# Two attention mixers: q and k of heads 4 to 7 projected ahead of v of heads 0 to 3, and the attention's items two slots later and closer together

## The chip, the cores and the metric

The kernel runs on one core of a Trainium2 chip. The time is device time of one execution, in microseconds (us); of several executions the median is given. The clock of TensorE is granted at one of two levels, 1.2 or 2.4 GHz, and the profile lists it as a share of full speed.

## What is computed

A transformer block with an mLSTM branch (the first block), then two layers of a second block, all for 256 rows (two tiles of 128, r = 0 and 1) and a width of 1024. The change is in the mixers of the second block's two layers, which are called mixer 0 and mixer 1 here. Cut to them, with 12 heads of 64, or 6 pairs of heads, and 4 memory heads:

```python
proj = rmsnorm(x, mix_norm[i]) @ w_in[i]           # 1024 -> 2560
q_s, k_s, v_s, q_m = split(proj, [768, 1536, 2304])
k_m, v_m = split(rmsnorm(mem, mem_norm[i]) @ w_mem_kv[i], 2)
q_m, k_m = rmsnorm per head
o_m = memory_attention(q_m, k_m, v_m)
if i == 0:   # mixer 0: 12 heads, q and k normed per head, relative bias
    o_s = chunked_rel_attention(q, k, v, a_rel_bias)
else:        # mixer 1: q, k normed and rotated; softmax minus lam times softmax
    q, k = apply_rope(q, cos, sin), apply_rope(k, cos, sin)
    o_s = rmsnorm(diff_attention(q, k, v, lam), b_subln) * (1 - lambda_init)
x = x + concat([o_s, o_m]) @ w_out[i]
```

Before and behind each mixer stands a gated feed-forward layer. All large products are made of three matmuls on split operands (high times high, low times high, high times low part), so each weight is split once by ScalarE (whi, the high part) and once by VectorE (wlo, the rest).

## The kernel before

Weights stream in units of 1 MB through three buffers. SyncE issues their DMA in one fixed order and refills a buffer when VectorE has split what was in it (lo_done). A mixer's projections are six pairs of units, s = 0 to 5: s = 0 is k and v of the memory, s = 1 to 5 are the 2560 columns of w_in in steps of 512. The columns are put in another order on the host by Z_ORDER, in blocks of 256: the blocks 0 to 2 are q, 3 to 5 k, 6 to 8 v (each for heads 0 to 3, 4 to 7 and 8 to 11) and 9 is the memory's q. Before, s = 1 holds q and k of heads 0 to 3, s = 2 v of heads 0 to 3 and the memory's q, s = 3 q and k of heads 4 to 7, s = 4 those of heads 8 to 11, s = 5 the other v.

The order of all work in a mixer is written out by hand in SLOTS = 60 slots. In slot h, TensorE does a quarter of a pair of units (dense(h), six matmuls of 512 columns; s = h // 8, r = h % 4 // 2), or, from slot 48, of the output product. Behind it come the small pieces that the tables name, in the order scores, product with v, turn, turn of heads, turn of an output:

- S_AT lists the slots of the scores of the 16 items of attention, T_AT (two slots later) those of the turn of their weights, V_AT (three slots later) those of the product with v. Four items make a group: heads 0 to 3 (kind R in mixer 0, D in mixer 1), the memory's attention (X), heads 4 to 7, heads 8 to 11. Items 0 and 1 of a group have r = 0, items 2 and 3 r = 1.
- HEAD_TURNS lists the slots in which q or k of a group is turned (L1972), copied by ScalarE (L820) and by VectorE (L1378, its low part).
- A tile n = 2s + r of the projections is done in slot 8s + 5 or 8s + 7. There ScalarE squares it for its norm (L594) and copies it out (L812). VectorE sums the squares one slot later (head_sum, L914), GpSimd makes the reciprocal roots (L446, L449), VectorE scales q and k with them in slots 8s + 9 and 8s + 10 (head_scale, L1397). In mixer 1 VectorE also rotates a tile of q and k, in the slot of its sum (rotated, L975 to L983, four operations).

ScalarE, VectorE and GpSimd work through the same slots in order, each its own queue. In slot h, ScalarE does first the exponentials of an item whose scores stand in slot h - 1 (L604), then a half of a unit's split (L540, in two of four slots), then the copy of an item's turn (L617), the tile, the heads. VectorE does the heads' rest, the sum, the scaling, the scores of an item (mask and maximum, L1020, or L1005 and L1007 for kind X), the rotation, half a split (L1368, in two of four slots), and the combination of the two softmaxes in mixer 1 (combine, L1034 to L1038).

The waits between them: scores of an item wait for sc_read of the item before, since they share two banks of PSUM (for a memory item: for its exponentials, which read the bank directly). A turn waits for the exponentials, in mixer 1 for the combination, and for the copy of the turn before it. A product with v waits for the copy of its turn and for v's tile (stream_evac, L1742), which in the first group is tile 4 + r before.

Of the kernel before, what the change touches and what calls it, by code (L numbers as in the profile page):

```python
# [87 lines left out]
SLOTS = 60  # L88
Z_ORDER = (0, 3, 6, 9, 1, 4, 2, 5, 7, 8)
Z_Q, Z_K, Z_V = (0, 768, 1024, 1536), (256, None, 1280, 1792), (512, None, 2048, 2304)  # L90
OUT_ROWS = (0, 3, 1, 2)
DENSE_BANKS = (2, 3, 6, 4, 5, 6, 4, 5, 6, 4, 5, 6)
S_AT = (25, 27, 29, 31, 33, 35, 37, 39, 43, 44, 46, 47, 48, 49, 50, 51)
T_AT, V_AT = tuple(h + 2 for h in S_AT), tuple(h + 3 for h in S_AT)
HEAD_TURNS = {16: (1, "k"), 21: (0, "k"), 23: (0, "q"), 26: (1, "q"), 36: (2, "k"), 38: (2, "q"), 44: (3, "k"), 46: (3, "q")}
HEAD_COUNT = {h: n for n, h in enumerate(sorted(HEAD_TURNS))}
# [3 lines left out]
E0 = (2, 12)  # L100
# [3 lines left out]
def tile_event(L, n):  # L104

    return n + (1 if L == 1 and n >= 8 else 0)
# [38 lines left out]
def build(nc, t, out):  # L145
# [7 lines left out]
    with ExitStack() as ctx:  # L153
# [261 lines left out]
        def _(pool):  # L415
# [90 lines left out]
            for L in range(2):  # L506
# [9 lines left out]
                for n in range(10):  # L516
                    e = e0 + tile_event(L, n)
                    if n == 8 and L == 1:
                        head_norm(e0 + SUB_EVENT[0], 4, 2 * HD)
                    if n in (4, 5):  # L520
                        query_norm(e, n - 4)
                    else:
                        head_norm(e, MH if n < 2 else 8, HD)
# [8 lines left out]
        def _(act):  # L532
# [260 lines left out]
            for L in range(2):  # L793
# [4 lines left out]
                def tile_out(k):  # L798
# [9 lines left out]
                    if s < 5:  # L808
                        v = slice(0, MW) if s == 0 else slice(256, 512) if s == 2 else slice(0, 512)
                        head_square(e0 + tile_event(L, k), src[:, v], v.stop - v.start, row)  # L810
# [57 lines left out]
        def _(dve):  # L868
# [116 lines left out]
            def scores(i):  # L985
# [18 lines left out]
                if kind == "X":  # L1004
                    link(dve.tensor_reduce(nmax[:, col], s, AX_X, ALU.max, negate=True))  # L1005
                    dve.wait_ge(hrs_ready, E0[L] + tile_event(L, 4 + r) + 1)
                    dve.tensor_tensor(nmax[:, col], nmax[:, col], qmr[:, MH * r + 2 * a:MH * r + 2 * a + 2], ALU.mult)\  # L1007
                        .then_inc(sc_read, 1)
                    return
# [349 lines left out]
            for L in range(2):  # L1359
# [78 lines left out]
                for h in range(SLOTS):  # L1438
# [6 lines left out]
                    if 0 <= h - 1 < 40 and (h - 1) % 8 in (5, 7):  # L1445
                        k = 2 * ((h - 1) // 8) + ((h - 1) % 8 == 7)
                        head_sum(e0 + tile_event(L, k), MH if k // 2 in (0, 2) else 8, HD)
                    if L == 1:
# [5 lines left out]
                    for r, d in enumerate((9, 10)):  # L1454
                        if h >= d and (h - d) % 8 == 0 and (h - d) // 8 in (0, 1, 3, 4):
                            head_scale(2 * ((h - d) // 8) + r)
                    if h - 1 in Y_TURNS[L]:
                        y_rest(Y_TURNS[L][h - 1])
                    if h in S_AT:
                        scores(i0 + S_AT.index(h))  # L1460
                    if L == 1 and (h - 1) // 8 in (1, 3, 4) and (h - 1) % 8 in (5, 7):
                        rotated(2 * ((h - 1) // 8) + ((h - 1) % 8 == 7))
# [18 lines left out]
        def _(pe):  # L1481
# [249 lines left out]
            def item_pv(i):  # L1731
# [7 lines left out]
                if L >= 0:  # L1739
                    g, base = (i - IT0[L]) // 4, STREAM0 + 12 * L  # L1740
                    if g != 1:
                        pe.wait_ge(stream_evac, base + (5 if g == 0 else 11) + r)  # L1742
                    if g > 0 and (i - IT0[L]) % 4 == 0:
                        pe.wait_ge(o_copied, 4 * L + g)
# [163 lines left out]
            for L in range(2):  # L1908
# [46 lines left out]
                def turn_heads(h):  # L1955
# [3 lines left out]
                    if (g, which) == (1, "q"):  # L1959
                        pe.wait_ge(stream_evac, base + 6)  # L1960
                    else:
                        pe.wait_ge(zn_ready, 8 * L + {1: 2, 0: 4, 2: 6, 3: 8}[g])
# [83 lines left out]
```

## Time and profile before

| | us |
|---|---|
| median of 3 runs | 1400.3 (1400.22 to 1401.07) |
| the profiled execution | 1398.78 |
| its span, first to last instruction | 1397.0 |
| TensorE busy | 1374.7 |
| VectorE busy | 940.4 |
| ScalarE busy | 710.7 |
| GpSimd busy | 132.3 |

The profile comes from one execution. Its page gives busy times, the chain of work that ended last and the costliest groups of instructions; the trace behind it answers questions on single stretches: who waited for whom, the timeline of an engine, busy time and granted clock of a stretch. Mixer 0 runs from about 585 us to 705 us of the span, mixer 1 from about 1080 us to 1205 us.

In a row, 1397.0 us of span and 1374.7 us of matmuls do not mean that TensorE is at its peak: matmuls overlap, and a row of 0.39 us starts every 0.227 us in an undisturbed stretch.

### The profile page before, as it was taken

Reading aid. Unit: us, or ns where it says so; the run is one execution under the profiler, and the core shown is the slowest. Engines: PE = TensorE matmul, PEld = TensorE weight load, DVE = VectorE, ACT = ScalarE, POOL = GpSimd, SP = SyncE. Lnnn points to the kernel's source line nnn. Section 1 sums busy time; section 2 is a strip of 40 time slices with the busy share of each in tenths; the row PEclk is TensorE's granted clock in tenths of the full one; section 3 lists DMA queues with packets and bytes.
Section 4 is the critical chain, followed back from the end, with each engine's and each line's share of the span. In section 5 each row is a group of like instructions: output and inputs, shape, how many; then the busy total and the mean of one; then the engine's idle time right before and its main releaser. Section 6 shows DMA issues by size and latency. Waiting matters only on the chain.

```text
span 1397.0 us, 19156 instructions
## 1 busy us (share of the span) xinstructions
PE 1374.7 (98%) x7381; PEld 1165.1 (83%) x7381; DVE 940.4 (67%) x1159; ACT 710.7 (51%) x919; POOL 132.3 (9%) x147
## 2 busy tenths in 40 slices
PE   7999999999999999999999999999999999999998
PEld 6988888888878888888888888888888877788887
DVE  5894667666667666766567666666667778666665
ACT  5556436444455444576654444444445666554442
POOL 5000003000030000032020000200000321300000
PEclk9999999999999999999999999999999999999999
DMA  9544457655555556543355555465555532465551
GB/s 282 175 157 145 152 179 278 207 196 192 181 168 194 180 183 200 188 152 121 99 173 196 196 180 191 153 200 198 192 183 178 172 130 91 153 199 191 184 199 69
DMA packets 164555, 246.34 MB, mean 176 GB/s; under 512 B 4904, under 2 KB 121812, under 8 KB 164368
## 3 DMA queue, kind: packets, MB, share of 16 engines
q1 hardware_dynamic: 161952, 240.14, 51.4%
q0 software_dynamic: 1776, 4.74, 1.2%
q8 instruction: 38, 0.62, 0.2%
q10 hardware_dynamic: 768, 0.66, 0.2%
q14 instruction: 21, 0.17, 0.0%
HBM read 244.45 MB, written 1.07 MB: 176 GB/s over the span
## 4 chain that ended last, share of the span: by engine, by line
PE 90%; DVE 4%; ACT 2%; issue 1%; POOL 1%; DMA 0%; SPq 0%; ACTq 0%; DVEq 0%
PE ps L1516 28%; PE ps L1484 15%; PE ps L1521 14%; PE ps L1486 14%; PE ps L1485 14%; PE ps L1757 2%; PE ps L1728 1%; PE ps L1509 1%; DVE xx L927 1%; ACT xx L575 1%; ACT pr L604 1%; DMA res<-in_x 0%; PE ps L1972 0%; DVE wlo L1368 0%; POOL ms L437 0%
## 5 line engine op out<-in xcount | busy, mean ns | idle before, releaser
L1516 PE MATMUL ps<-xx,whi 128*128 128x512 f32 x1760 | 443.5, 393 | 2.7 <-DVE xx L927 2.7
L1516 PEld LDWEIGHTS ps<-xx,whi 128*128 128x128 f32 x1760 | 318.4, 189 | 64.6 <-issue 3.6
L886 DVE TENSOR_TENSOR wlo<-raw,whi 128x2048 fp32r<-128x2048 f32 x120 | 275.1, 2292 | 94.1 <-ACT whi L548 94.1
L548 ACT ACTIVATE whi<-raw 128x2048 fp32r<-128x2048 f32 x120 | 229.5, 1913 | 122.4 <-PE ps L1486 122.4
L1521 PEld LDWEIGHTS ps<-xx,wlo 128*128 128x128 f32 x1760 | 241.3, 190 | 18.2
L540 ACT ACTIVATE whi<-raw 128x2048 fp32r<-128x2048 f32 (+1 forms) x136 | 207.1, 1537 | 89.3 <-PE ps L1486 80.2
L1521 PE MATMUL ps<-xx,wlo 128*128 128x256 f32 x1760 | 246.8, 282 | 0.0
L1484 PE MATMUL ps<-whi,hhi 128*128 128x512 f32 x504 | 199.2, 395 | 1.7 <-DVE hlo L1072 1.7
L1485 PE MATMUL ps<-wlo,hhi 128*128 128x512 f32 x504 | 196.8, 390 | 0.0
L1486 PE MATMUL ps<-whi,hlo 128*128 128x512 f32 x504 | 196.4, 390 | 0.0
L881 DVE TENSOR_TENSOR wlo<-raw,whi 128x2048 fp32r<-128x2048 f32 x76 | 173.3, 2286 | 26.7 <-ACT whi L540 26.5
L1484 PE MATMUL ps<-whi,xx 128*128 128x512 f32 x400 | 163.8, 410 | 1.1 <-DVE xx L927 0.8
L1486 PE MATMUL ps<-whi,xx 128*128 128x512 f32 x400 | 157.1, 393 | 0.0
L1485 PE MATMUL ps<-wlo,xx 128*128 128x512 f32 x400 | 156.3, 391 | 0.0
L634 ACT ACTIVATE sc<-ps 128x512 f32<-128x512 f32 x55 | 32.8, 596 | 164.1 <-PE ps L1521 164.1
L1484 PEld LDWEIGHTS ps<-whi,hhi 128*128 128x128 f32 x504 | 94.9, 188 | 20.5 <-DVE hlo L1072 3.0
L1486 PEld LDWEIGHTS ps<-whi,hlo 128*128 128x128 f32 x504 | 94.6, 188 | 20.3
L1485 PEld LDWEIGHTS ps<-wlo,hhi 128*128 128x128 f32 x504 | 94.9, 188 | 16.9
L437 POOL TENSOR_SCALAR ms<-ss 128x1 f32<-128x1 f32 x18 | 27.1, 1504 | 793.5 <-ACT xn L558 793.3
L640 ACT ACTIVATE pr<-ps 128x512 f32<-128x512 f32 x55 | 32.8, 596 | 131.9 <-PE ps L1521 131.9
L1047 DVE TENSOR_TENSOR sc<-ps,sc 128x512 f32<-128x512 f32 x55 | 38.0, 691 | 90.8 <-ACT sc L634 90.8
L1486 PEld LDWEIGHTS ps<-whi,xx 128*128 128x128 f32 x400 | 75.3, 188 | 16.6
(252 smaller groups left out, 1356.4 us busy)
## 6 DMA issues: line engine op xcount, KB each, us to landing
raw<-in_ffn_w_gate SPq DMA_DIRECT2D x44, 1024.0 KB, 5.1
raw<-in_ffn_w_up SPq DMA_DIRECT2D x44, 1024.0 KB, 5.1
raw<-in_ffn_w_down SPq DMA_DIRECT2D x44, 1024.0 KB, 4.8
raw<-in_w_in SPq DMA_DIRECT2D x41, 1024.0 KB, 5.0
raw<-in_w_gate_up SPq DMA_DIRECT2D x22, 1024.0 KB, 5.1
raw<-in_w_out SPq DMA_DIRECT2D x12, 1024.0 KB, 4.8
raw<-in_w_down SPq DMA_DIRECT2D x11, 1024.0 KB, 4.8
raw<-in_w_mem_kv SPq DMA_DIRECT2D x4, 1024.0 KB, 5.1
```

What stands on the lines that cost most here:

```text
L540: ins = act.activation(whi[:, slot, v], raw[:, slot, v], ACT.Copy)
L548: act.activation(whi[:, c % 3, :], raw[:, c % 3, :], ACT.Copy).then_inc(hi_done, 1)
L634: act.activation(halves(gsc), gate_parts(bank)[1], ACT.Copy).then_inc(gate_cross, 1)
L640: act.activation(halves(ups), gate_parts(2)[1], ACT.Copy).then_inc(up_cross, 1)
L881: dve.tensor_tensor(wlo[:, u % 3, v], raw[:, u % 3, v], whi[:, u % 3, v], ALU.subtract)\
L886: dve.tensor_tensor(wlo[:, c % 3, :], raw[:, c % 3, :], whi[:, c % 3, :], ALU.subtract)\
L1047: dve.tensor_tensor(halves(gsc), gate_parts(bank)[0], halves(gsc), ALU.add).then_inc(gate_sum, 1)
L1484: pe.matmul(o, stat[0], mov[0], start=start, stop=False)
L1485: pe.matmul(o, stat[0], mov[1], start=False, stop=False)
L1486: return pe.matmul(o, stat[1], mov[0], start=False, stop=stop)
L1516: return pe.matmul(ps[:, bank + n, :], whi[:, slot, 256 * k + P * n:256 * k + P * n + P], both, start=start, stop=False)
L1521: return pe.matmul(ps[:, bank + n, 0:SEQ], wlo[:, slot, 256 * k + P * n:256 * k + P * n + P], xhi[:, k, :], start=False, stop=stop)
```

## The change

Z_ORDER now puts q and k of heads 4 to 7 into s = 2, and v of heads 0 to 3 with the memory's q into s = 3. All that names a tile follows: the columns in z2 (Z_Q, Z_V), which tiles are normed as the memory's q (6 and 7 instead of 4 and 5), which are scaled and rotated (4 and 5 instead of 6 and 7), and which tile the first group's v and the turn of the memory's q wait for. The items of the first group move from slots 25, 27, 29, 31 to 27, 29, 31, 32, those of the memory's from 33, 35, 37, 39 to 35, 36, 38, 39; their turns and products go with them. The turn of the memory's q moves from slot 26 to 33. The second half of the items, from slot 43 on, stays.

```diff
-Z_ORDER = (0, 3, 6, 9, 1, 4, 2, 5, 7, 8)
-Z_Q, Z_K, Z_V = (0, 768, 1024, 1536), (256, None, 1280, 1792), (512, None, 2048, 2304)
+Z_ORDER = (0, 3, 1, 4, 6, 9, 2, 5, 7, 8)
+Z_Q, Z_K, Z_V = (0, 1280, 512, 1536), (256, None, 768, 1792), (1024, None, 2048, 2304)
...
-S_AT = (25, 27, 29, 31, 33, 35, 37, 39, 43, 44, 46, 47, 48, 49, 50, 51)
+S_AT = (27, 29, 31, 32, 35, 36, 38, 39, 43, 44, 46, 47, 48, 49, 50, 51)
...
-HEAD_TURNS = {16: (1, "k"), 21: (0, "k"), 23: (0, "q"), 26: (1, "q"), 36: (2, "k"), 38: (2, "q"), 44: (3, "k"), 46: (3, "q")}
+HEAD_TURNS = {16: (1, "k"), 21: (0, "k"), 23: (0, "q"), 33: (1, "q"), 36: (2, "k"), 38: (2, "q"), 44: (3, "k"), 46: (3, "q")}
...
-                    if n in (4, 5):
-                        query_norm(e, n - 4)
+                    if n in (6, 7):
+                        query_norm(e, n - 6)
...
-                        v = slice(0, MW) if s == 0 else slice(256, 512) if s == 2 else slice(0, 512)
+                        v = slice(0, MW) if s == 0 else slice(256, 512) if s == 3 else slice(0, 512)
...
-                        if h >= d and (h - d) % 8 == 0 and (h - d) // 8 in (0, 1, 3, 4):
+                        if h >= d and (h - d) % 8 == 0 and (h - d) // 8 in (0, 1, 2, 4):
...
-                    if L == 1 and (h - 1) // 8 in (1, 3, 4) and (h - 1) % 8 in (5, 7):
+                    if L == 1 and (h - 1) // 8 in (1, 2, 4) and (h - 1) % 8 in (5, 7):
...
-                        pe.wait_ge(stream_evac, base + (5 if g == 0 else 11) + r)
+                        pe.wait_ge(stream_evac, base + (7 if g == 0 else 11) + r)
...
-                        pe.wait_ge(stream_evac, base + 6)
+                        pe.wait_ge(stream_evac, base + 8)
```

The order of VectorE's queue in mixer 1, from the heads' rest of slot 22 (L1378) to the scores of item 0 (L1020) and the split behind them, before:

```order
L1378 SCALAR_TENSOR_TENSOR heads_t<-ps,heads_t 128x512
L914 TENSOR_REDUCE hss<-sq 128x4
L1368 TENSOR_TENSOR wlo<-raw,whi 128x1024 x2
L1378 SCALAR_TENSOR_TENSOR heads_t<-ps,heads_t 128x512
L914 TENSOR_REDUCE hss<-sq 128x4
L1020 ISA sc,nmax<-ps,cst 128x128
L1020 ISA nmax 128x1
```

The same place after the change, from the sum of slot 22 on:

```order
L1368 TENSOR_TENSOR wlo<-raw,whi 128x1024 x2
L1378 SCALAR_TENSOR_TENSOR heads_t<-ps,heads_t 128x512
L914 TENSOR_REDUCE hss<-sq 128x8
L975 TENSOR_TENSOR work<-work,ropes 128x512
L980 TENSOR_TENSOR work<-work,ropes 128x256 x2
L983 TENSOR_TENSOR work<-work 128x512
L1397 TENSOR_TENSOR work<-work,hrs 128x512 x2
L1368 TENSOR_TENSOR wlo<-raw,whi 128x1024
L1020 ISA sc,nmax<-ps,cst 128x128
L1020 ISA nmax 128x1
```

Two rotations (L975 to L983, the first of them ahead of these rows), two scalings (L1397) and one half split (L1368) now stand ahead of item 0's scores.

The order of ScalarE's queue in mixer 1, from the table load ahead of the first exponentials (L604), before:

```order
L604 ACT_TABLE_LOAD
L604 ACTIVATE pr,sums<-sc,nmax 128x128 x2
L820 ACTIVATE heads_t<-ps,colg 128x512
L617 ACTIVATE pT<-ps 128x128
L604 ACTIVATE pr,sums<-sc,nmax 128x128 x2
L540 ACTIVATE whi<-raw 128x1024 x2
L617 ACTIVATE pT<-ps 128x128
```

And after the change, to the exponentials of item 1:

```order
L604 ACT_TABLE_LOAD
L604 ACTIVATE pr,sums<-sc,nmax 128x128 x2
L540 ACTIVATE whi<-raw 128x1024 x2
L617 ACTIVATE pT<-ps 128x128
L594 ACTIVATE sq<-ps,rstd 128x256
L812 ACTIVATE work<-ps,rstd 128x512
L604 ACTIVATE pr,sums<-sc,nmax 128x128 x2
```

The two half splits (L540) now stand between item 0's exponentials and the copy of its turn (L617), and behind that the tile with v (L594, L812), which item 0's product needs.

## Rows read from the trace of the kernel before

**Rows 1.** The page, part 1: busy time, share of the span, instructions of each engine.
```profile
PE 1374.7 (98%) x7381; PEld 1165.1 (83%) x7381; DVE 940.4 (67%) x1159; ACT 710.7 (51%) x919; POOL 132.3 (9%) x147
```

**Rows 2.** Waits of TensorE: waiter, released by, us in total, times, longest.
```profile
PE ps L1728 <- DVE work L1038: 1.4, 1, 1.4
PE ps L1484 <- DVE nmax L1020: 1.2, 2, 1.0
...
PE ps L1484 <- ACT pr L604: 0.3, 1, 0.3
```

**Rows 3.** Timeline of TensorE, mixer 1, slots 33 and 34: start, length, operation, [idle before].
```profile
1135.63 0.39 PE L1484 MATMUL ps<-heads_t 64*128 64x256 f32 x2 [0.95 <-DVE nmax L1020]
...
1137.64 0.69 PE L1728 MATMUL ps<-cst,work 128*128 128x128 f32 x2 [1.38 <-DVE work L1038]
1137.98 0.78 PE L1484 MATMUL ps<-whi,xx 128*128 128x512 f32 x1
...
1140.67 0.61 PE L1757 MATMUL ps<-work,pT 128*128 128x128 f32 x4
```

**Rows 4.** Windows: length, busy of PE, PEld, DVE, ACT, POOL, clock, DMA, GB/s.
```profile
1137.70:1140.70 3.00, 3.00 (x9) 2.43 (x10) 2.93 (x6) 1.07 (x2) 2.26 (x2) 0.51 0.96 325
...
1184.00:1188.00 4.00, 2.44 (x14) 2.20 (x15) 3.64 (x12) 2.47 (x7) 0.00 (x0) 1.00 0.00 0
```

**Rows 5.** Timeline of VectorE, mixer 1, slots 16 to 32.
```profile
1107.04 0.68 DVE L914 TENSOR_REDUCE hss<-sq 128x8 f32<-128x512 f32 x1
1107.64 0.68 DVE L975 TENSOR_TENSOR work<-work,ropes 128x512 f32<-128x512 f32 x1
...
1109.75 0.75 DVE L1378 SCALAR_TENSOR_TENSOR heads_t<-ps,colg,heads_t 128x512 fp32r<-128x512 f32 x1
1110.42 1.28 DVE L1397 TENSOR_TENSOR work<-work,hrs 128x512 f32<-128x512 f32 x2
...
1114.28 0.69 DVE L1378 SCALAR_TENSOR_TENSOR heads_t<-ps,heads_t 128x512 fp32r<-128x512 f32 x1 [0.30 <-ACT heads_t L820]
...
1115.21 2.35 DVE L1368 TENSOR_TENSOR wlo<-raw,whi 128x1024 fp32r<-128x1024 f32 x2
...
1119.61 0.29 DVE L1020 CUSTOM_DVE_ANT_0 sc<-ps,cst 128x128 f32<-128x128 f32 x1 [1.12 <-PE ps L1486]
...
1121.56 0.16 DVE L1034 RECIPROCAL cf<-sums 128x1 f32<-128x1 f32 x1 [1.44 <-ACT pr L604]
...
1122.01 0.35 DVE L1038 SCALAR_TENSOR_TENSOR work<-pr,cf 128x128 f32<-128x128 f32 x1
...
1135.40 0.08 DVE L1020 DVE_READ_ACCUMULATOR2_ANT nmax<- 128x1 f32 x1
```

**Rows 6.** Timeline of ScalarE, mixer 1, slots 21 to 29.
```profile
1112.70 0.48 ACT L594 ACTIVATE sq<-ps,rstd 128x256 f32<-128x256 f32 x1 [0.66 <-PE ps L1486]
1113.07 0.68 ACT L812 ACTIVATE work<-ps,rstd 128x512 f32<-128x512 f32 x1
...
1124.61 0.40 ACT L604 ACTIVATE pr<-sc,nmax 128x128 f32<-128x128 f32 x1 [0.60 <-DVE nmax L1020]
...
1125.40 1.99 ACT L540 ACTIVATE whi<-raw 128x1024 fp32r<-128x1024 f32 x2
1127.56 0.28 ACT L617 ACTIVATE pT<-ps 128x128 f32<-128x128 f32 x1 [0.17 <-PE ps L1728]
```

**Rows 7.** Timeline of TensorE, mixer 1: first matmuls of slots 25 and 26.
```profile
1117.52 0.40 PE L1484 MATMUL ps<-whi,xx 128*128 128x512 f32 x1
...
1119.48 0.50 PE L1484 MATMUL ps<-whi,xx 128*128 128x512 f32 x1
```

**Rows 8.** Timeline of VectorE, mixer 0: heads' rest of slot 22.
```profile
617.43 0.75 DVE L1378 SCALAR_TENSOR_TENSOR heads_t<-ps,colg,heads_t 128x512 fp32r<-128x512 f32 x1 [2.80 <-ACT heads_t L820]
```

**Rows 9.** Timeline of GpSimd, mixer 0: one norm of eight heads.
```profile
637.46 0.57 POOL L446 TENSOR_SCALAR hms<-hss 128x8 f32<-128x8 f32 x1 [1.80 <-DVE hss L914]
638.11 1.64 POOL L449 TENSOR_TENSOR hrs<-hms,mhalf 128x8 f32<-128x8 f32 x1
```

More of the change, by code:

```diff
@@ L1005, in scores @@
                     link(dve.tensor_reduce(nmax[:, col], s, AX_X, ALU.max, negate=True))
-                    dve.wait_ge(hrs_ready, E0[L] + tile_event(L, 4 + r) + 1)
+                    dve.wait_ge(hrs_ready, E0[L] + tile_event(L, 6 + r) + 1)
                     dve.tensor_tensor(nmax[:, col], nmax[:, col], qmr[:, MH * r + 2 * a:MH * r + 2 * a + 2], ALU.mult)\
@@ L1446, in _ @@
                         k = 2 * ((h - 1) // 8) + ((h - 1) % 8 == 7)
-                        head_sum(e0 + tile_event(L, k), MH if k // 2 in (0, 2) else 8, HD)
+                        head_sum(e0 + tile_event(L, k), MH if k // 2 in (0, 3) else 8, HD)
                     if L == 1:
```

## The prediction

> **What bounds the kernel now.** I read the page first, then the waits of TensorE, then its timeline in the two mixers, then VectorE's and ScalarE's. TensorE is busy 98% of the span [rows 1], and the change gives it no matmul more or less. So the change can move only two things: the time that TensorE stands still inside the mixers, and the small cost of going from dense matmuls to attention pieces and back. I call the items of a mixer 0 to 15, in the order of S_AT, and S(i), T(i) and V(i) the scores, the turn and the product with v of item i. All long stalls that the change can touch are in mixer 1 [rows 2], where q and k are rotated on VectorE. In slot 33, S(4) comes at 1135.63, after 0.95 us of idle time, and T(3) at 1137.64, after another 1.38 us [rows 3]. The first waits for VectorE's scores of item 3, the second for its combination of the two softmaxes. Then the dense slot 34 takes from 1137.98 to 1140.67, 2.69 us [rows 3]; without a stall such a slot is six matmuls of 0.227 us, 1.36, and some 0.1 us for coming back from small pieces, 1.46. The granted clock of that stretch is 0.51 of full speed (the lower level, 1.2 GHz), against 1.00 after it [rows 4]: TensorE had been idle twice within the 3 us before. A third wait, 0.3 us for the exponentials of item 4, follows [rows 2].
>
> **What the change takes away.** In slots 30 and 32 VectorE sums and rotates the tiles 6 and 7 while it also has item 2's and 3's scores to do. After the change tiles 6 and 7 are v and the memory's q, with no rotation, so this stall goes: against a run without waits S(4) is 1.03 us late and T(3) 1.45 more (the idle times [rows 3], and 0.07 each for the overlap with the matmul ahead that a late one loses), the slow clock adds 1.36 (2.69 less 1.46 in slot 34, and 0.13 in T(3)), and S(5) 0.38. In all 4.2 us.
>
> **What it puts in its place, mixer 1.** The same rotations now stand in slots 22 and 24, ahead of item 0 on a strict queue. The prices are start to next start; VectorE starts the next operation 0.08 before the end of the last (the sum at 1107.04 lasts 0.68, the next row starts at 1107.64) [rows 5]. So a sum of 512 columns 0.60; a rotation 1107.64 to 1109.75, 2.11; two scalings 1.28 less 0.08, 1.20; two half splits of weights 2.35 less 0.08, 2.27, and one 1.14; the heads' rest 0.60. The chain starts with the heads' rest of slot 21, at 1114.28 before, and 0.21 later now, since ScalarE squares 512 columns instead of 256 just ahead (0.57 against 0.37; ScalarE's next start is 0.11 before an end, so the square of 256 at 1112.70 costs 0.37, and one of 512 what the copy of 512 behind it does, 0.68 less 0.11 [rows 6]). So: 1114.49, rest 0.60, sum 0.60, rotation 2.11, two splits 2.27, rest 0.60, sum 0.60, rotation 2.11, two scalings 1.20, one split 1.14. Item 0's scores begin at 1125.7 and are there 0.5 us later [rows 5], at 1126.25. Before, VectorE stood idle 1.12 us ahead of these scores, at 1119.61 [rows 5].
>
> When does TensorE want them? Slot 25 starts at 1117.52 and, with its scores, ends at 1119.48 [rows 7]: 1.96 us, of which the scores are 0.6. Now slots 25 and 26 are bare (1.36 each), slot 27 has S(0) (1.96), slot 28 is bare but comes back from small pieces (1.46), and in slot 29 S(1) is due after 1.46 and 0.1, at 1125.24. S(1) overwrites the banks that item 0's scores are read from, so it waits for 1126.25, and 0.15 for the signal (VectorE's last row for item 3 ends at 1135.48 [rows 5], S(4) starts at 1135.63 [rows 3]): **a stall of 1.2 us.** Then T(0) waits for combine(0): exponentials of item 0 end at about 1127.3 (0.8 to 0.9 [rows 6]), one split is in VectorE's queue meanwhile, and the combination takes 0.8, from 1121.56 to 1122.36 [rows 5], so 1128.2. T(0) would be due at 1126.9: **a stall of 1.4 us.** This is the pair of stalls of before over again, 4 slots earlier, so I take it that the clock halves again.
>
> Behind it stands ScalarE's queue. V(0) in slot 30 needs v of heads 0 to 3, a tile that ScalarE copies out in slot 29, behind two half splits (1.9), the copy of T(0) (0.2), a square (0.37) and the copy (0.68) [rows 6]: 1127.2 and these make 1130.3. At full clock V(0) is due at 1129.8, a stall of 0.5; at the lower clock it is due at 1131.0 and the wait is hidden. So here the halved clock costs 1.2 less 0.5, 0.7 us. From there I followed both queues slot by slot with the same prices, where items 2 and 3 have 256 columns: exponentials 1.0 instead of 0.8, scores 0.75 instead of 0.5, an estimate from those of 128. Exponentials of item 2 wait for the copy of tile 7, VectorE's scores of item 3 wait for combine(2), exponentials of item 3 for those and for a half split; another half split stands ahead of the copy of T(2). That copy ends at 1140.2 (1139.9 at full clock), while V(2) in slot 34 is due at 1139.2: **1.0 us.** S(5) in slot 36 comes one slot, not two, behind S(4), and waits for a maximum and two exponentials of 256 columns. Those of 128 take 0.5 and 0.8; between these and their doubles (1.3 and 2.6) I take 2.1, and 0.15 of signal, against 1.85 us from the end of S(4) to where S(5) is due: 0.4 us late. S(7) is 0.25 late for the same reason. Counted to the start of slot 43, from which on nothing is moved, the sum of new stalls is 1.2 + 1.4 + 1.2 + 1.0 + 0.4 + 0.25 = 5.4 us, less 4.2 that go, less 0.3 (next paragraph): **+0.9 us.** The waits behind slot 43 are VectorE's, which is then about as late as TensorE is, so they neither grow nor cover this.
>
> **Pieces closer together.** Attention pieces stand in slots 25 to 42 before, 18 slots, and in 27 and 29 to 42 after, 15. Each saved return costs 0.1 us less (1.46 against 1.36): -0.3 us in each mixer.
>
> **Mixer 0** has no rotations. The same row of VectorE stands at 617.43 there and at 1114.28 in mixer 1 [rows 5, 8], so I give its times on mixer 1's clock. VectorE does in slots 21 to 26 what is listed above without 4.2 us of rotations, but then meets GpSimd: the second norm (0.57 and 1.64 [rows 9]) is there at 1121.7 and VectorE waits until then. Scaling 0.6 and split 1.14 bring it to 1123.5 at item 0's scores, whose result is due at 1125.2: no stall. ScalarE is next: scores 0.5, exponentials 0.8, half splits 1.9, copy of T(0) 0.3, square 0.37, copy 0.68, with the signals 1128.15. V(0) is due at 1127.3: **a new stall of 0.85 us**, where V(0) before needed a tile copied out several slots earlier. S(5) comes just in time. With the 0.3 saved: +0.6 us.
>
> DMA: the queue on SyncE has the same transfers. A refill waits for the weights' split on VectorE, which is up to 2.6 us later in slots 22 to 27 than before; those units are used 4 or more slots (over 5 us) after their split, so I cost it at nothing; with that cover gone it would be at most those 2.6 us in mixer 1.
>
> **Sum.** 0.9 + 0.6 = +1.5 us on the profiled span of 1397.0 (execution 1398.8), the same on the median of 1400.3: **1401.8 us.** Each chain is good to some 0.3 us, the clock's effect to 0.7 either way.
>
> **A rule against the row.** The clock fell after 0.95 and 1.38 us of idle time 0.5 us apart, and stayed at 1.00 in the 4 us from 1184, of which TensorE was busy 2.44 [rows 4], one stall of 1.6 us. The Trainium skill, in "TensorE: Matmul & The Clock Gate", section "A second HAM failure mode: psum-queue depth-cycling", tells that frequent short idles between groups of matmuls make the clock swing; the trace agrees for the pair, not for the single stall. By that rule the clustered stalls of slots 29 and 34 would each bring a slow stretch.
>
> **Rivals.** (a) The stall simply goes: VectorE reaches item 0's scores before 1124.9 because it catches up in slots 22 to 26, where S(0) is two slots later. Then -4.2 in mixer 1, -0.3 in mixer 0 and no V(0) wait: 1395.8 us. For it: the two slots give 2.7 us. Against: the moved work is 4.2 us of rotation and 1.2 of scaling, 5.4 us without the longer sums, and the 2.7 with the 1.1 of idle time cover only 3.8. Chance 0.10. (b) The moved stalls are smaller than I add up and the V(2) chain gives way: half of 5.4 us stays; 1399.1 us. Chance 0.15. (c) Slower: the clock drops more often. Each slow slot costs 1.2 to 1.4 us; one more behind V(2) and one behind V(0) of mixer 0 give +2.7, 1404.5 us. It decides whether a stall of about 1 us alone is enough; the row at 1184 speaks against it, the three stalls within 12 us in mixer 1 for it. Chance 0.13. (d) The forecast, 1400.6 to 1403: 0.62. That the change leaves the order as it was is excluded: the rows of the order above differ at both places.
>
> **Numbers.** A measurement of this kernel can tell about 0.2%, 2.8 us, from no change. Faster by more: 0.10, case (a). Slower by more: 0.15, case (c) and the edge of (d). Same: 0.75. The range that holds 8 in 10 leaves out (a) and the far end of (c): 1398.4 to 1404.2.
>
> **What would show it.** In mixer 1, TensorE's S at slot 29 waits on VectorE's L1020 for 1 to 1.4 us and T(0) on L1038 for about as long, followed by one stretch near 0.51; no wait before the X items' first scores. In both mixers the first L1757 waits for ScalarE: 0.85 us in mixer 0. If VectorE has idle time ahead of item 0's scores in mixer 1, the forecast is wrong.

## The result, and the profile after

The changed kernel takes 1404.49 us (median of 14 runs, 1402.22 to 1405.96), the kernel before, beside it, 1400.75 (14 runs, 1398.73 to 1402.74). The ratio is 1.0026, with a 95% interval of 1.0018 to 1.0033: slower by 3.7 us, where 1401.8 was forecast and 1404.2 was the end of the range. It is outside the range by 0.3 us and just past the bound of 0.2%.

The page of the changed kernel, part 1:

```profile
span 1403.0 us, 19156 instructions
...
PE 1377.7 (98%) x7381; PEld 1167.1 (83%) x7381; DVE 941.0 (67%) x1159; ACT 710.1 (51%) x919; POOL 132.8 (9%) x147
```

Against [rows 1] the work is the same, with as many matmuls, and the span is 6.0 us longer. Not all of it is the change's. The two profiles differ at the very start, in the first dense matmuls. TensorE's timeline of the kernel before:

```profile
11.84 0.40 PE L1485 MATMUL ps<-wlo,xx 128*128 128x512 f32 x1
12.07 0.39 PE L1486 MATMUL ps<-whi,xx 128*128 128x512 f32 x1
```

and of the changed kernel:

```profile
12.13 0.63 PE L1485 MATMUL ps<-wlo,xx 128*128 128x512 f32 x1
12.56 0.63 PE L1486 MATMUL ps<-whi,xx 128*128 128x512 f32 x1
```

The same instructions, on the same data, stand 0.23 us apart in one execution and 0.43 in the other. By the start of slot 20 of mixer 0, which no edit has touched, the changed kernel is 2.3 us behind (615.16 against 612.84). Of the eleven kernels below, which do not touch this part either, ten lost 1.7 to 3.3 us there and one 0.1: the profiled execution of the kernel before, with 1398.8 us near the bottom of its own runs, had the rare good start. So I do not compare spans. I measure a slot from the start of its first dense matmul to that of the next slot, and call a kernel's **lag** in a mixer how much later than the kernel before it reaches a slot, counted from slot 20 of that mixer. The **bare length** of a slot is what it takes in a kernel where nothing in it waits. At slot 60 the changed kernel's lag is +1.78 us in mixer 0 and +1.85 in mixer 1. Together 3.6 us, the difference of the medians (3.7).

Its waits of TensorE (waiter, released by, us in total, times, longest), those that answer to [rows 2]:

```profile
PE ps L1484 <- DVE nmax L1020: 1.4, 2, 1.1
PE ps L1728 <- DVE work L1038: 1.3, 1, 1.3
PE ps L1757 <- ACT pT L617: 1.2, 2, 0.8
PE ps L1484 <- ACT pr L604: 1.2, 3, 0.5
PE ps L1757 <- ACT work L812: 1.1, 1, 1.1
```

The two waits on VectorE have changed little in size: a stall like that of before is there, elsewhere. Three kinds of wait on ScalarE are new or larger, 3.5 us against 0.3. Where they stand, in its timeline of TensorE, the first two rows in mixer 0, the rest in mixer 1:

```profile
633.89 0.63 PE L1757 MATMUL ps<-work,pT 128*128 128x64 f32 x4 [1.07 <-ACT work L812]
...
657.58 0.39 PE L1484 MATMUL ps<-heads_t 64*128 64x256 f32 x2 [0.53 <-ACT pr L604]
...
1130.40 0.33 PE L1484 MATMUL ps<-heads_t 64*128 64x128 f32 x2 [1.11 <-DVE nmax L1020]
...
1132.26 0.33 PE L1728 MATMUL ps<-cst,work 128*128 128x128 f32 x1 [1.30 <-DVE work L1038]
1132.34 0.65 PE L1484 MATMUL ps<-whi,xx 128*128 128x512 f32 x1
...
1134.92 0.63 PE L1757 MATMUL ps<-work,pT 128*128 128x128 f32 x2
...
1144.58 0.71 PE L1757 MATMUL ps<-work,pT 128*128 128x128 f32 x4 [0.81 <-ACT pT L617]
...
1149.67 0.40 PE L1484 MATMUL ps<-heads_t 64*128 64x256 f32 x2 [0.21 <-ACT pr L604]
...
1158.42 0.39 PE L1484 MATMUL ps<-heads_t 64*128 64x256 f32 x2 [0.43 <-ACT pr L604]
...
1164.16 1.10 PE L1757 MATMUL ps<-work,pT 128*128 128x64 f32 x8 [0.37 <-ACT pT L617]
```

In mixer 1 the rows are S(1) and T(0) in slot 29, where the stalls of S(4) and T(3) [rows 3] have gone; the dense slot behind them, 2.58 us from 1132.34 to 1134.92; V(0) without a wait; then V(2), S(5), S(7) and, unforeseen, V(6). In mixer 0 they are V(0), forecast, and S(7), not forecast. The slow slot is at the lower level of the clock again, as in [rows 4]; a window of the changed kernel (length, busy time of PE, granted clock, DMA share, GB/s):

```profile
1132.50:1135.80 3.30, 3.30 (x11) 0.50 0.96 301
```

**Where mixer 0 waits.** V(0) waits for the copy of v's tile, ScalarE's L812; ScalarE waits for VectorE, and VectorE for GpSimd. The changed kernel's timeline of GpSimd:

```profile
621.39 1.10 POOL L446 TENSOR_SCALAR hms<-hss 128x8 f32<-128x8 f32 x1 [7.51 <-DVE hss L914]
622.57 2.49 POOL L449 TENSOR_TENSOR hrs<-hms,mhalf 128x8 f32<-128x8 f32 x1
625.15 0.20 POOL L446 TENSOR_SCALAR hms<-hss 128x8 f32<-128x8 f32 x1
625.43 1.95 POOL L449 TENSOR_TENSOR hrs<-hms,mhalf 128x8 f32<-128x8 f32 x1
```

of VectorE:

```profile
625.17 0.72 DVE L1397 TENSOR_TENSOR work<-work,hrs 128x512 f32<-128x512 f32 x1 [0.34 <-POOL hrs L449]
627.48 0.69 DVE L1397 TENSOR_TENSOR work<-work,hrs 128x512 f32<-128x512 f32 x1 [1.60 <-POOL hrs L449]
...
629.22 0.28 DVE L1020 CUSTOM_DVE_ANT_0 sc<-ps,work 128x128 f32<-128x128 f32 x1
```

and of ScalarE, first the way to V(0), then (from 655.26) the way to S(7) in mixer 0, last that to V(6) in mixer 1:

```profile
629.76 0.40 ACT L604 ACTIVATE pr<-sc,nmax 128x128 f32<-128x128 f32 x1 [3.45 <-DVE nmax L1020]
...
630.55 1.99 ACT L540 ACTIVATE whi<-raw 128x1024 fp32r<-128x1024 f32 x2
632.44 0.36 ACT L617 ACTIVATE pT<-ps 128x256 f32<-128x256 f32 x1
632.71 0.46 ACT L594 ACTIVATE sq<-ps,rstd 128x256 f32<-128x256 f32 x1
633.06 0.68 ACT L812 ACTIVATE work<-ps,rstd 128x512 f32<-128x512 f32 x1
...
655.26 0.60 ACT L617 ACTIVATE pT<-ps 128x512 f32<-128x512 f32 x1 [0.89 <-PE ps L1728]
655.76 0.68 ACT L820 ACTIVATE heads_t<-ps,colg 128x512 fp32r<-128x512 f32 x1
656.33 0.57 ACT L604 ACTIVATE pr<-ps,nmax,small 128x256 f32<-128x256 f32 x1
...
1161.48 0.56 ACT L604 ACTIVATE pr<-ps,nmax,small 128x256 f32<-128x256 f32 x1 [1.95 <-DVE nmax L1007]
...
1163.52 0.59 ACT L617 ACTIVATE pT<-ps 128x512 f32<-128x512 f32 x1
```

The exponentials of item 6 (656.33), which S(7) waits for, stand behind two copies. The copy of T(6) (1163.52), which V(6) waits for, stands behind the exponentials of item 7 and a half split, and those waited 1.95 us for a maximum that VectorE takes behind a rotation.

In mixer 1, VectorE goes from the last half split to item 0's scores without idle time:

```profile
1128.71 1.22 DVE L1368 TENSOR_TENSOR wlo<-raw,whi 128x1024 fp32r<-128x1024 f32 x1
1129.84 0.28 DVE L1020 CUSTOM_DVE_ANT_0 sc<-ps,cst 128x128 f32<-128x128 f32 x1
```

### The profile page after: what moved, and what is told of

It is laid out like the page before. It is cut to its first block, busy times and chain, and to the rows that moved or that the text cites. A ratio compares the mean times of both kernels' runs of the same rounds, so it can differ in the third digit from the quotient of the medians.

```text
span 1403.0 us, 19156 instructions
## 1 busy us (share of the span) xinstructions
PE 1377.7 (98%) x7381; PEld 1167.1 (83%) x7381; DVE 941.0 (67%) x1159; ACT 710.1 (51%) x919; POOL 132.8 (9%) x147
## 3 DMA queue, kind: packets, MB, share of 16 engines
HBM read 244.45 MB, written 1.07 MB: 175 GB/s over the span
## 4 chain that ended last, share of the span: by engine, by line
PE 89%; DVE 4%; ACT 3%; issue 2%; POOL 1%; DMA 0%; SPq 0%; ACTq 0%; DVEq 0%
PE ps L1516 28%; PE ps L1521 14%; PE ps L1484 14%; PE ps L1486 14%; PE ps L1485 14%; PE ps L1757 2%; PE ps L1728 1%; PE ps L1509 1%; ACT pr L604 1%; DVE wlo L1368 1%; DVE xx L927 1%; ACT xx L575 1%; ACT whi L540 1%; DMA res<-in_x 0%; POOL hrs L449 0%
## 5 line engine op out<-in xcount | busy, mean ns | idle before, releaser
L540 ACT ACTIVATE whi<-raw 128x2048 fp32r<-128x2048 f32 (+1 forms) x136 | 207.2, 1536 | 91.6 <-PE ps L1486 83.6
```

The costliest lines, as they stand in the source:

```text
L540: ins = act.activation(whi[:, slot, v], raw[:, slot, v], ACT.Copy)
```

## The experiments

All but the last three were run once each, beside the kernel before on the same chip (1401.5 us for the first four, 1402.0 for the next four). What they show is read from lags and waits, not from the times. A slot without a wait repeats in these profiles to some 0.03 us, a stalled one less well: slot 30 of mixer 1 takes 2.86, 2.97 and 2.99 us in three kernels that are alike up to there. So in mixer 1 a difference of lags under 0.15 us is not read.

**Half of the change: the slots without the columns.** The tables of slots and turns are the changed kernel's, the column order, and all that follows it, that of before.

```diff
-Z_ORDER = (0, 3, 1, 4, 6, 9, 2, 5, 7, 8)
+Z_ORDER = (0, 3, 6, 9, 1, 4, 2, 5, 7, 8)
```

> Column order and tiles as before the change, but the slots of the changed kernel (items at 27, 29, 31, 32, 35, 36, 38, 39, turn of the memory's q at 33). Theory 1, queues (v's tile stands late on ScalarE, the rotations stand early on VectorE, the second of two adjacent memory items waits for the exponentials of the first): in mixer 0 the wait of V(0) in slot 30 is gone (a slot of 1.8 us instead of 3.1), only the wait of S(7) in slot 39 (0.6) stays, so slot 43 begins 0.3 to 0.6 us later against the kernel before, where the changed kernel has 1.8. In mixer 1 the rotations are in slots 30 and 32 as before, with items closer behind them: the stall of slots 31 to 34 stays, 4 us or more, and slot 43 is 1 to 3 us later than before. Theory 2, closeness alone costs: both mixers lose as much as the changed kernel does, 1.8 us each.

Measured: 1402.7 us. As theory 1 had it, the lag in mixer 0 is +0.5 at slot 60: slot 30 is 1.83 us long, without a wait, against 3.14 in the changed kernel, and slot 39 keeps its 3.63 (its bare length is 3.05). In mixer 1 the lag is +1.2. Its timeline of TensorE, mixer 1:

```profile
1136.21 0.39 PE L1484 MATMUL ps<-heads_t 64*128 64x256 f32 x2 [2.45 <-DVE nmax L1020]
...
1141.93 0.71 PE L1757 MATMUL ps<-work,pT 128*128 128x128 f32 x4 [1.23 <-ACT pT L617]
```

The rotations of tiles 6 and 7 still meet the scores, now item 2's, in slot 32: one wait of 2.45 us, and no stretch at the lower clock behind it. So the columns take out this stall and put in those of slot 29 and of V(0). S(7) in both mixers and V(6) in mixer 1 (slot 41 at 3.32 us) are late by the closer slots alone. V(2) and S(5) of mixer 1 are late too (slots 34 and 36 at 3.69 and 3.20), but here also behind the rotations, so for these two the run does not tell the causes apart. The other half, the columns with the slots of before, was not run.

**The moved rotations left out.** This kernel leaves out the rotation of tiles 4 and 5 in mixer 1.

```diff
-                    if L == 1 and (h - 1) // 8 in (1, 2, 4) and (h - 1) % 8 in (5, 7):
+                    if L == 1 and (h - 1) // 8 in (1, 4) and (h - 1) % 8 in (5, 7):
```

> The changed kernel without the rotation of q and k of heads 4 to 7 in mixer 1 (left out, four operations of VectorE on each of two tiles, 4.2 us). Theory 1: the stalls of S(1) and T(0) in slot 29 (1.1 and 1.3 us idle) go, the stretch at half clock with them; V(0) then waits for ScalarE in mixer 1 as in mixer 0 (1 us), and V(2) waits less or not; slot 43 of mixer 1 begins 3 to 4 us earlier than in the changed kernel. Theory 2: slot 29 waits on for the scores of item 0, less than 1 us is gained. Mixer 0 is not touched: 1.8 us over before either way.

Measured: 1400.0 us; the lag in mixer 1 is −0.8, 2.6 us less than the changed kernel's, in mixer 0 it is unchanged. Timeline of TensorE, mixer 1:

```profile
1128.37 0.33 PE L1728 MATMUL ps<-cst,work 128*128 128x128 f32 x1 [0.78 <-DVE work L1038]
...
1130.51 0.46 PE L1757 MATMUL ps<-work,pT 128*128 128x128 f32 x2 [0.41 <-ACT work L812]
```

S(1) no longer waits and no slow slot follows, but T(0) and V(0) still wait: 4.2 us less of work on VectorE buy 2.6 us, less than the 3 to 4 expected. T(0) was expected not to wait and V(2) to wait less, but slot 34 keeps its 3.13 us: V(2)'s wait is not of the rotations. As in the sum: at full clock V(0) was to be late by itself.

**ScalarE's half splits behind the copies.** The two splits of slots 28 and 29 go behind the copy of v's tile, in both mixers.

```diff
-                    if (h + 8) % 4 < 2:
+                    if (h + 8) % 4 < 2 and h not in (28, 29):
...
+                    if h == 29:
+                        for k in (28, 29):
+                            c = u + (k + 8) // 4
+                            hi(c, c % 3, k % 4)
```

> The changed kernel, but ScalarE does the two half splits of slots 28 and 29 behind the copies of slot 29 (the turn of item 0 and v's tile) in both mixers. Theory 1: V(0) in slot 30 of mixer 0 no longer waits (3.1 to 1.85 us), slot 43 there is 1.3 us earlier; in mixer 1 V(0) was hidden behind the half clock and little changes, at most 0.5 us. Theory 2: slot 30 stays at 3.1 us, since the wait is then for VectorE's scores and the exponentials and not for the splits.

Measured: 1404.0 us. In mixer 0 slot 30 falls from 3.14 to 2.19 us, 0.35 above its bare length, lag +0.8: 1.0 us gained where 1.3 was expected. In mixer 1 the lag rises to +2.3, 0.4 more than the changed kernel's. So in mixer 0 the two splits are three quarters of V(0)'s wait; the rest lies ahead of them, in item 0's scores and exponentials. In mixer 1 slot 30 keeps 2.80 us, and slots 32 and 34 lose 0.26 and 0.15 us by the late splits.

**One rotation moved away.** In mixer 1 the rotation of tile 5 goes from slot 24 to 33 and its scaling from 26 to 34; the tile is first turned in slot 36.

```diff
-                    if L == 1 and (h - 1) // 8 in (1, 2, 4) and (h - 1) % 8 in (5, 7):
+                    if L == 1 and (h - 1) // 8 in (1, 2, 4) and (h - 1) % 8 in (5, 7) and h != 24:
...
+                    if L == 1 and h == 33:
+                        rotated(5)
```

> The changed kernel, but in mixer 1 the rotation of tile 5 is moved from slot 24 to slot 33 and its scaling from 26 to 34, where VectorE has little. Theory 1: 2.7 us less stand ahead of item 0's scores, so S(1) in slot 29 does not wait, T(0) waits 0.5 us at most, there is no stretch at half clock, and V(0) waits for ScalarE for 0.5 to 1 us instead; slot 43 of mixer 1 begins 2 to 4 us earlier than in the changed kernel. Theory 2: as the changed kernel within 1 us.

Measured: 1402.3 us, the lag in mixer 1 −0.6, 2.4 us less than the changed kernel's. Slot 29 falls from 4.57 to 2.02 us and slot 30 from 2.86 to 2.09, no stretch at the lower clock. But S(5) in slot 36 now waits for the exponentials of item 4, whose maximum VectorE takes behind the moved rotation and scaling. Timeline of TensorE:

```profile
1147.22 0.39 PE L1489 MATMUL ps<-heads_t 64*128 64x256 f32 x2 [1.12 <-ACT pr L604]
```

Rotation and scaling of one tile (2.7 us of VectorE) are enough to bring the pair of stalls and the slow clock, 3.3 us of TensorE in slots 29 and 30.

**Other slots for the memory's items**: 34, 36, 37, 39 instead of 35, 36, 38, 39, the turn of their q in slot 32.

```diff
-S_AT = (27, 29, 31, 32, 35, 36, 38, 39, 43, 44, 46, 47, 48, 49, 50, 51)
+S_AT = (27, 29, 31, 32, 34, 36, 37, 39, 43, 44, 46, 47, 48, 49, 50, 51)
```

> The changed kernel with the memory's items at 34, 36, 37, 39 instead of 35, 36, 38, 39 (turn of the memory's q at 32). Theory 1: S(7) now stands two slots behind S(6), so the waits of slot 39 (0.6 us in both mixers) and of V(6) in slot 41 of mixer 1 (0.65) go, and S(6) in slot 37 waits for S(5)'s exponentials instead, 0 to 0.5 us. Slot 43 begins 0.4 us earlier in mixer 0 and 0.5 to 1 us earlier in mixer 1 than in the changed kernel. Theory 2, any pair in adjacent slots costs 0.6 us wherever it stands: no gain, the wait moves to slot 37.

Measured: 1403.9 us; lag +2.0 in mixer 0 (0.2 worse than the changed kernel's) and +1.3 in mixer 1 (0.6 better). S(7) is on time, but S(4) and S(6), one slot earlier each, wait for the heads' rest (1.23 us in mixer 1) and for exponentials (0.5 and 0.4). In mixer 0 the 0.4 us of theory 1 did not come; the wait moved to slot 37, as theory 2 has it. Wider spacing of two items only picks who waits for the same queues.

**The same slots with the queues rearranged**: half splits late in mixer 0; in mixer 1 the rotation of tile 5 in slot 29, its scaling in 33, and the copy of T(2) ahead of the exponentials of item 3.

```diff
+                    first = L == 1 and h == 33
+                    if first:
+                        evac_pT(i0 + T_AT.index(h))
...
+                        if L == 1 and h == 33 and r == 1:
+                            head_scale(5)
...
+                    if L == 1 and h == 29:
+                        rotated(5)
```

> The changed kernel with the items as in the run before this one, and three moves in the queues: in mixer 0 ScalarE's half splits of slots 28 and 29 behind the copies of slot 29; in mixer 1 the rotation of tile 5 in slot 29 behind the scores of item 1 (VectorE waits 2 us there) and its scaling in slot 33, and ScalarE's copy of T(2) ahead of the exponentials of item 3. Theory 1: mixer 0 loses 0.4 us against the kernel before instead of 1.8; in mixer 1 no wait in slot 29, 0.2 to 0.5 us in slots 30 and 34, none in 39 and 41: 1.5 to 3 us less than the kernel before at slot 43. Theory 2, the pieces delay each other by their number whatever the order: mixer 1 stays within 1 us of the kernel before.

Measured: 1401.4 us; lag +1.0 in mixer 0, −0.1 in mixer 1. Its timeline of TensorE, and the windows (length, busy time of PE, granted clock, DMA share, GB/s) behind it:

```profile
1140.49 0.39 PE L1496 MATMUL ps<-heads_t 64*128 64x256 f32 x2 [1.69 <-DVE heads_t L1385]
```

```profile
1141.80:1144.90 3.10, 3.10 (x10) 0.50 0.00 0
```

Here S(4), in slot 34, alone waits 1.69 us, and the clock halves behind it. That wait was not expected, and neither mixer gained what theory 1 has (+0.4, and 1.5 to 3 us less than before).

**The rearranged queues with the changed kernel's slots**, the two lines of the tables put back and nothing else.

> As the run before this one, but with the items of the changed kernel (35, 36, 38, 39). Theory 1: the waits of slot 39 (0.6 us, both mixers) and 41 (0.65, mixer 1) stay, all else as there, so it is 0.5 us slower in mixer 0 and 1 us slower in mixer 1. Theory 2: no difference from it.

Measured: 1399.3 us; lag +0.8 in mixer 0, −2.4 in mixer 1. Slots 29, 30 and 34 take 2.02, 2.10 and 2.43 us (4.57, 2.86 and 3.13 in the changed kernel), slots 39 and 41 stay at 3.55 and 3.33; no stretch at the lower clock. Both theories missed: the waits of slots 39 and 41 stayed, but S(4)'s 1.69 us and the slow slot went, so that it is 2.3 us faster in mixer 1 than the kernel above, not 1 us slower. The change, with three operations moved within their queues, beats the kernel before in mixer 1.

**The same idea on the kernel before**: its rotation of tile 6 behind the combination of item 3.

```diff
-                    if L == 1 and (h - 1) // 8 in (1, 3, 4) and (h - 1) % 8 in (5, 7):
+                    if L == 1 and (h - 1) // 8 in (1, 3, 4) and (h - 1) % 8 in (5, 7) and h != 30:
...
+                        if h == 31:
+                            rotated(6)
```

> The kernel before with one move: the rotation of tile 6 in mixer 1 stands behind the combination of item 3 (slot 31) instead of in slot 30. Theory 1: the stall of the kernel before comes from that rotation ahead of item 3's scores, so S(4) and T(3) in slot 33 wait 0.3 us at most, there is no stretch at half clock, and S(5) in slot 35 waits up to 1.5 us instead, since VectorE is as late there as before; slot 43 of mixer 1 begins 2 to 3.5 us earlier than in the kernel before. Theory 2, the queue is too full anyway: the stall moves to slot 35 whole, less than 1 us is gained. Mixer 0 as before.

Measured: 1404.2 us, lag +2.1 in mixer 1, where theory 1 had 2 to 3.5 us less than before: a miss by over 4 us. Slots 33 and 34 are rid of their stalls, and slot 35 takes 7.17 us. Its timeline of TensorE and two windows:

```profile
1146.25 0.59 PE L1486 MATMUL ps<-heads_t 64*128 64x256 f32 x2 [3.84 <-ACT pr L604]
```

```profile
1144.50:1151.30 6.80, 5.05 (x20) 0.50 0.10 15
1151.50:1154.00 2.50, 2.50 (x19) 1.00 0.89 364
```

In this order of columns the maximum of item 4 stands behind both rotations. Counted from slot 20, S(5) starts where it did before (1146.25 here, 1142.99 there, with a start 3.26 us earlier). So putting one rotation off only brought the stall together, at 3.84 us, and all of the +2.1 lies behind S(5), in a stretch of over 6 us at the lower clock where there were some 3. A rotation can be put off for longer in the changed kernel: its tile 5 is summed in slot 24 and first turned in slot 36, while before, tiles 6 and 7 were summed in slots 30 and 32 and turned in the same slot 36. That room is what the new column order does buy.

**Each mixer with its own tables**: mixer 0 with the columns and slots of before, mixer 1 with the change and the rearranged queues.

```diff
+Z_ORDER = ((0, 3, 6, 9, 1, 4, 2, 5, 7, 8), (0, 3, 1, 4, 6, 9, 2, 5, 7, 8))
...
+S_AT = ((25, 27, 29, 31, 33, 35, 37, 39, 43, 44, 46, 47, 48, 49, 50, 51),
+        (27, 29, 31, 32, 35, 36, 38, 39, 43, 44, 46, 47, 48, 49, 50, 51))
```

> Mixer 0 keeps the columns, the slots and the places of the kernel before; mixer 1 has the change, and with it the three queue edits of the run before (the rotation of tile 5 in slot 29, its scaling in slot 33, the copy of T(2) ahead of the exponentials of item 3). Theory 1 (each mixer's gain or loss is its own, and adds): mixer 0 level with before (0.0 us by its slots), mixer 1 2.4 us shorter at its end, no stretch at the lower clock, so 2.4 us below before, whatever the start of the kernel takes. Theory 2 (the two mixers share something, for instance the time at which VectorE or a DMA queue comes to mixer 1): mixer 1 of another length than in that run by over 0.3 us.

Measured: 1398.12 us (median of 8) against 1400.89 (21 runs), recorded ratio 0.9975 (0.9965 to 0.9986), where the two medians alone give 0.9980. Lag 0.00 in mixer 0 and −2.47 in mixer 1: the mixers add, as theory 1 has it.

**The same, with ScalarE rearranged in slots 38 and 40 of mixer 1.**

```diff
+                    first = L == 1 and h in (33, 40)
...
+                    if h - 1 in S_AT[L] and (L == 0 or h != 39):
...
+                    if L == 1 and h == 38:
+                        exps(i0 + S_AT[L].index(h))
```

> The kernel before this one with two more moves on ScalarE in mixer 1: the exponentials of item 6 go into slot 38, ahead of the copy of T(5) and of the heads' copy, and the copy of T(6) in slot 40 goes ahead of the exponentials of item 7. Theory 1 (S(7) in slot 39 waits for exponentials that stand behind two copies, V(6) in slot 41 for a copy that stands behind exponentials that wait for a maximum): slot 39 shorter by 0.5 us and slot 41 by 0.6, 3.5 us below before. Theory 2 (the exponentials of item 6 are late since VectorE's maximum of item 6 is): ScalarE waits in slot 38 and the copies behind it come later, slot 39 or 40 grows by what slot 41 gains, 2.4 us below before or less.

Measured: 1397.86 us (median of 8), ratio 0.9976 (0.9966 to 0.9987). Slot 39 goes from 3.55 to 3.21 us and slot 41 from 3.31 to 2.67, as expected in size, but slot 42 grows from 2.27 to 2.78: the exponentials of item 7, now second, make the copy of T(7) late, and V(7) waits for it. Lag −2.96, 0.5 less than the kernel above in place of 1.1, and by the times the two can't be told apart.

**These two moves alone on the changed kernel**, in both mixers.

> The changed kernel with the same two moves on ScalarE and nothing else, in both mixers. Theory 1: slot 39 loses its wait in both mixers (0.6 us in mixer 0, 0.5 in mixer 1), slot 41 its wait in mixer 1 (0.6); the waits ahead of them (slot 30 of mixer 0, slots 29, 30, 34 and 36 of mixer 1) stay as they are: 1.7 us less than the changed kernel, 2 us above before. Theory 2: the maximum of item 6 is what ends last, and the two moves give 0.3 us or nothing.

Measured: 1403.22 us (median of 11), ratio to the kernel before 1.0009 (1.0000 to 1.0018). Slot 39 loses 0.58 us in mixer 0 and 0.33 in mixer 1, slot 41 0.65 in mixer 1, and slot 42 takes 0.43 and 0.53 back. The stalls of slots 29, 30, 34 and 36 are as they were. So the waits of S(7) and V(6) are the order of ScalarE's queue, as read; together they cost 1.74 us, this order gives 0.8 of it, half of the 1.7 expected, and the lags are +1.65 and +1.22. The lags together, 2.9 us, are more than the 1.3 us of the ratio and the 2.3 us between the medians; why is open.

## Why the prediction missed

By its steps, as lags:

**Right: what the change takes away.** The slots 33, 34 and 35 of before were 2.61, 1.22 and 0.40 us above their bare lengths, 4.23 together, for the 4.2 forecast. The DMA, costed at nothing, cost nothing: none of TensorE's waits in the mixers is for weights.

**Right: the pair of stalls that takes its place.** S(1) and T(0) stood idle for 1.11 and 1.30 us, for stalls of 1.2 and 1.4 forecast, both on the lines named, followed by one slow stretch. Slot 29 is 2.55 us above its bare 2.02, for 2.6 forecast; slot 30 costs 1.25 for 1.2, with V(0) hidden by the lower clock as the sum had it. VectorE has no idle time ahead of item 0's scores there. The run without the rotations and the one with one rotation moved show that they are the cause. V(2) is late by 0.98 for 1.0, and S(5) by 0.27 for 0.4.

**Wrong: "V(0) is due at 1127.3: a new stall of 0.85 us" (mixer 0).** The place, the waiter and the releaser are right; it costs 1.30. The largest mis-sized term is GpSimd's norm. I took 0.57 and 1.64 us [rows 9] for each; the two took 1.10 + 2.49 and 0.20 + 1.95, so VectorE waited 0.34 and 1.60 us. That makes 0.25 of the 0.45 us: the chain of the forecast, set to begin at 619.96 where VectorE's heads' rest begins here, has item 0's scores at 628.97, and they begin at 629.22. Of the rest, 0.12 is that V(0) was due earlier (1.47 us into its slot, 632.65 for 632.77) and 0.07 the lost overlap, which I had counted in mixer 1 alone. The price stood in the trace of the kernel before, in a stretch that I did not read. Its timeline of GpSimd, mixer 0:

```profile
605.88 1.11 POOL L446 TENSOR_SCALAR hms<-hss 128x8 f32<-128x8 f32 x1 [4.37 <-DVE hss L914]
607.07 2.48 POOL L449 TENSOR_TENSOR hrs<-hms,mhalf 128x8 f32<-128x8 f32 x1
609.64 0.20 POOL L446 TENSOR_SCALAR hms<-hss 128x8 f32<-128x8 f32 x1
609.92 1.64 POOL L449 TENSOR_TENSOR hrs<-hms,mhalf 128x8 f32<-128x8 f32 x1
```

This is two norms one behind the other, the situation to be costed, while my rows were of one with VectorE idle for most of it. What VectorE does decides the price of the first operation. The kernel before has these two rows of VectorE, the half splits beside GpSimd's 605.88 and the scaling beside its 637.46 [rows 9]:

```profile
605.71 2.35 DVE L1368 TENSOR_TENSOR wlo<-raw,whi 128x1024 fp32r<-128x1024 f32 x2
...
637.28 0.68 DVE L1397 TENSOR_TENSOR work<-work,hrs 128x512 f32<-128x512 f32 x1
```

and this row of GpSimd, on four heads, where VectorE is idle:

```profile
1146.87 0.20 POOL L446 TENSOR_SCALAR hms<-hss 128x4 f32<-128x4 f32 x1 [6.27 <-DVE hss L914]
```

On eight heads it takes 0.20 us as well, at 609.64 above, and in the changed kernel at 654.61, after 14.42 us without work. So idle time does not make it long. It is longer where a scaling or a half split of VectorE began just ahead of it. Then it ends with that one: at 606.99, where the first of the two half splits ends at 606.9, and at 638.03, where the scaling ends at 637.96. The Trainium skill, in "Trainium Architecture — The Big Picture", section "What this means for kernel authors", says that VectorE and GpSimd contend for a shared port pair, which one of them holds alone. These rows agree for the first operation. The second took 1.64 us with VectorE idle, 1.95 and 2.49 where a scaling and a half split ran on beside its first 0.46 and 1.0 us. No run here isolates it.

**Wrong: nothing for S(7) in mixer 0, and 0.25 in mixer 1.** It costs 0.58 and 0.52. I had followed its exponentials to VectorE's maximum; they are queued behind a copy of T(5) and the heads' copy on ScalarE, 1.07 us from 655.26 to 656.33. The run with slots alone has both waits without the columns, and the one with the two moves loses them, in mixer 1 all but 0.2 us.

**Missing: V(6) in slot 41 of mixer 1, 0.64 us.** The prediction says that I followed both queues slot by slot; for this one I did not price the copy of T(6) behind the exponentials of item 7. The same run shows it.

**Too large: "-0.3 us in each mixer"** for the saved returns. In mixer 0, +1.78 less 1.30 and 0.58 leaves −0.1, and the same subtraction leaves −0.2 in mixer 1. Where the rest goes is open; the fullest slot is slot 38, with four pieces and 3.87 us.

**Too small: the slow clock** has a tail of 0.3 us into slot 31 that the 1.36 of before did not have.

The sum: mixer 0 was forecast at +0.6 and is +1.8 (0.45 + 0.58 + 0.2 more). Mixer 1 was forecast at +0.9 and is +1.85: V(6) 0.64, S(7) 0.27, the tail 0.3 and the returns 0.1 more, stalls that were over-sized by 0.1 less, and 0.27 us that slot 43 gives back. The last was denied: "neither grow nor cover" holds from slot 44 on. The other 0.55 us of the miss is the median of before itself, 1400.3 of 3 runs and 1400.75 of 14, and rounding.

**The rivals.** (a), that the stall simply goes, and (b), that half of the new stalls stay, failed. (c), 1404.5 us, has the right time for the wrong reason: no second slow stretch came. The 0.81 us wait of V(2) and the 1.07 us of V(0) in mixer 0 left the clock alone, so the rule weighed in the prediction held for the pair and not for these. The forecast had the large stall, its place and the slow slot right. It was short by 2.1 us, and most of that are steps it had wrong or left out, small waits for ScalarE.

## What to carry to other kernels

When pieces are packed closer, walk every queue that feeds them through every slot, for each consumer separately: here four waits for ScalarE, busy 51% of the span, were 0.3 to 0.6 us larger than costed and made up most of the miss, while the large stall was sized to 0.1 us. Take an operation's price from a row with the same neighbours on the other engines, and price a second one in a row by its own row. When a stall only moves, ask whether the operation that causes it is needed there: the rotation of a tile that is first turned twelve slots later, placed behind the urgent work, turned +1.85 us in this mixer into −0.6, and, in a better slot and with the copy of T(2) moved ahead, into −2.4.

## What the runs showed of the hardware

**The start.** The first dense matmuls run 0.23 or 0.43 us apart in different executions, the whole difference 2 to 3 us, and the granted clock of a window over them is 1.00 in both. 0.43 us is also the pace of the dense slot at the lower level, six in the 2.58 us from 1132.34; whether it is the same thing is open. Below about 3 us, two profiles of this kernel are only comparable slot by slot.

**The clock.** It halved for one slot, some 3.3 us, behind two idle times of 0.95 and 1.38 or 1.11 and 1.30 us with little work between them, and behind a single one of 1.69 with the queues rearranged; for over 6 us around a single one of 3.84. It did not behind a single 2.45 us (slots alone). What tells 1.69 from 2.45 is open: the length of an idle time alone does not.

**GpSimd.** One operation on 128x8 values took 0.20 to 1.11 us and one 1.63 to 2.49 us in the same kernel, without a change of its shape. Where a scaling or a half split of VectorE had begun just ahead of the first, it lasted until that one was done: 0.57 us beside a scaling of 0.68, 1.10 and 1.11 beside a half split of 1.22, against 0.20 without.
